# A decoder layer on eight cores: the second norm in smaller steps, the front's downs and the load order rearranged

### What is the reference?

```python
mods = c_act @ w_ada[l] + b_ada[l]            # 9 x 1024: shift, scale, gate for three sub-layers
u = modulate(h, sh1, sc1)
f = swiglu(u, ffn1_w1, ffn1_w3, ffn1_w2)      # (silu(u @ w1) * (u @ w3)) @ w2, D_FF = 2816
h = layer_norm(ALPHA * h + 0.5 * (1 + gt1) * f, ln1_g, ln1_b)
u = modulate(h, sh2, sc2)
z = u @ w_in + b_in                           # q, k, v and the pool channels
y = concat([attention(z), pool(z)]) @ w_out + b_out
h = layer_norm(ALPHA * h + (1 + gt2) * y, ln2_g, ln2_b)
u = modulate(h, sh3, sc3)
f = swiglu(u, ffn2_w1, ffn2_w3, ffn2_w2)
h = layer_norm(ALPHA * h + 0.5 * (1 + gt3) * f, ln3_g, ln3_b)
```

### What does the change do?

In ffn1's front, chunks 4 to 7 of the reduction are taken one at a time over the two first panels and both tiles, instead of in pairs; the downs of block 1 come ahead of the first product of block 2, whose high and low parts move behind the second tile of block 1 on ScalarE and VectorE. In LOADS, d3 comes ahead of w5, w7 ahead of a9 and d6, and d6 behind a9; two ada rows are taken in block 3 instead of block 4. At the second layer norm, the normalised rows are written, transposed and modulated in three steps (256, 256, 512 columns) instead of two halves, and split into high and low as chunks 0, 1, 2-3, 4-5, 6-7; the first 256 columns are transposed into bank 3. One filler matmul behind these transposes is gone.

```diff
-    ... ("A", 3, 1): 2, ("A", 4, 1): 2, ("A", 4, 2): 4, ...
+    ... ("A", 3, 1): 2, ("A", 3, 2): 2, ("A", 4, 2): 4, ...
...
 LOADS = (
-    "d0 w2 d1 w3 a4 d2 w4 w5 d3 a5 w6 d4 a6 a7 d5 a8 a9 d6 w7 w8 d7 w9 a10 d8 w10 a11 d9 a12 "
+    "d0 w2 d1 w3 a4 d2 w4 d3 w5 a5 w6 d4 a6 a7 d5 a8 w7 a9 d6 w8 d7 w9 a10 d8 w10 a11 d9 a12 "
...
+        NORM_STEPS = (((0, 4), (4, KC)), ((0, 4), (4, KC)), ((0, 2), (2, 4), (4, KC)))
+
+        def normed(l, k):
+
+            at_bank = 3 if l == 2 and k < 2 else NORM_BANKS[l][k // 4]
+            return ps[:, at_bank, k % 4 * P:(k % 4 + 1) * P]
...
             def norm_transposes(l, tile):
-                for k in range(KC):
-                    if k % 4 == 0:
-                        pe.wait_ge(n_ok, 2 * l + k // 4 + 1)
-                    mm = pe.transpose(ps[:, NORM_BANKS[l][k // 4], k % 4 * P:(k % 4 + 1) * P], h[tile][:, k * P:(k + 1) * P], ident)
-                    if k % 4 == 3:
-                        mm.then_inc(nt_done, 1)
+                steps = NORM_STEPS[l]
+                for n, (k0, k1) in enumerate(steps):
+                    pe.wait_ge(n_ok, 2 * l + n + 1)
+                    for k in range(k0, k1):
+                        mm = pe.transpose(normed(l, k), h[tile][:, k * P:(k + 1) * P], ident)
+                    mm.then_inc(nt_done, 1)
...
-            first_panels(1, 1)
-            for q in (2, 3):
+            first_panels(1, 2, 4)
+            for k in range(KC // 2, KC):
                 for w in range(FIRST):
-                    first_panels(w, q)
+                    first_panels(w, k, k + 1)
             for tile in range(2):
                 gated_transposes(tile)
             down(0)
             gated_transposes(2)
             down(1)
             gated_transposes(3)
+            down(2)
+            down(3)
             up(4)
-            down(2)
             up(5, 0, 4)
             gated_transposes(4)
             up(5, 4, KC)
-            down(3)
...
             norm_transposes(2, OWN)
-            stay_busy(2, 1)
...
-                up(e, 0, 4, U3 if i == 0 else None)
-                if i > 0:
+                if i == 0:
+                    up(e, 0, 2, U3, per=1)
+                    up(e, 2, KC, U3 + 1)
+                else:
+                    up(e, 0, 4)
                     gated_transposes(e - 1)
-                up(e, 4, KC, U3 if i == 0 else None)
+                    up(e, 4, KC)
...
@@ scalar @@
-            high_part(2, 0, 4)
             gated_high(2)
             for j in range(2):
                 w2_high(1, j)
             gated_high(3)
+            high_part(2, 0, 4)
...
@@ vector @@
+            def last_input(k0, k1):
+
+                u = tmp[:, k0 * P:k1 * P].rearrange("p (k n) -> p k n", n=P)
+                x_h, x_l = u_hi[:, OWN, k0:k1], u_lo[:, OWN, k0:k1]
+                done = k1 if k1 <= 2 else k1 // 2 + 1
+                dve.wait_ge(u32_ok, 3 * KC + k1)
+                dve.tensor_copy(x_h, u).then_inc(uh_ok, 1)
+                dve.wait_ge(uh_ok, 2 * KC + done)
+                dve.tensor_tensor(x_l, u, x_h.bitcast(f32), ALU.subtract).then_inc(u_ready, 1)
...
-                for cols in halves:
+                for k0, k1 in NORM_STEPS[l]:
+                    cols = slice(k0 * P, k1 * P)
                     dve.tensor_scalar(x[:, cols], x[:, cols], mean_var[:, 0:1], rstd, ALU.subtract, ALU.mult).then_inc(n_ok, 1)
...
-            low_part(dve, 2, 0, 4)
             gated_low(2)
             w2_low(1, 0, 2)
             gated_low(3)
+            low_part(dve, 2, 0, 4)
...
             norm_stats(2)
             normalise(2)
+            last_input(0, 1)
+            last_input(1, 2)
+            last_input(2, 4)
             low_part(dve, G0, 2, 3)
-            input_parts(2, OWN, 0, 2)
+            last_input(4, 6)
             low_part(dve, G0, 3, 4)
-            input_parts(2, OWN, 2, 4)
+            last_input(6, 8)
             low_part(dve, G0 + 1, 0, 4)
```

More of the change, by code:

```diff
@@ L159 @@
 U1, U2P, U2O, U3 = 0, 8, 12, 16
+U3_ALL = U3 + KC // 2 + 1
 def above(eng, sem, n):
@@ L473, in bank, with up @@
                 return ps[:, up_bank(e)]
-            def up(e, k0=0, k1=KC, base=None):
+            def up(e, k0=0, k1=KC, base=None, per=2):
                 f, i, tile, w = step(e)
@@ L479, in up @@
                     pe.wait_ge(g_ok, e - 3 if e < FRONT + 2 else e - 1)
-                mm = panel_product(bank(e), w, tile, k0, k1, base, first=tile == PREV or f == 1)
+                mm = panel_product(bank(e), w, tile, k0, k1, base, per, first=tile == PREV or f == 1)
                 if k1 == KC:
@@ L569, in _, with first_panels @@
             stay_busy(TR + 1, 4)
-            def first_panels(w, q):
+            def first_panels(w, k0, k1):
                 for tile in range(2):
-                    mm = panel_product(bank(2 * w + tile), w, tile, 2 * q, 2 * q + 2, U1, per=1, first=tile == PREV)
-                    if q == EARLY - 1:
+                    mm = panel_product(bank(2 * w + tile), w, tile, k0, k1, U1, per=1, first=tile == PREV)
+                    if k1 == KC:
                         mm.then_inc(up_done, 1)
-            first_panels(0, 0)
-            first_panels(0, 1)
+            first_panels(0, 0, 2)
+            first_panels(0, 2, 4)
             stay_busy(0, 2)
-            first_panels(1, 0)
+            first_panels(1, 0, 2)
             stay_busy(0, 2)
-            first_panels(1, 1)
-            for q in (2, 3):
+            first_panels(1, 2, 4)
+            for k in range(KC // 2, KC):
                 for w in range(FIRST):
-                    first_panels(w, q)
+                    first_panels(w, k, k + 1)
             for tile in range(2):
@@ L793, in modulate @@
                     act.wait_ge(z_done, 1)
[L794 to L798, removed]
+                for n, (k0, k1) in enumerate(NORM_STEPS[l]):
+                    act.wait_ge(nt_done, 2 * l + n + 1)
+                    for k in range(k0, k1):
+                        act.activation(tmp[:, k * P:(k + 1) * P], normed(l, k), ACT.Identity,
+                                       bias=coef[:, sub, 1, k:k + 1], scale=coef[:, sub, 0, k:k + 1]).then_inc(u32_ok, 1)
             def residual(l):
                 act.wait_ge(keep_ok, 5)
-                act.wait_ge(u_ready, (U2O, U3)[l - 1] + KC // 2)
+                act.wait_ge(u_ready, (U2O + KC // 2, U3_ALL)[l - 1])
                 for k in range(KC):
-                    act.activation(turned[:, k], ps[:, NORM_BANKS[l][k // 4], k % 4 * P:(k % 4 + 1) * P], ACT.Identity,
+                    act.activation(turned[:, k], normed(l, k), ACT.Identity,
                                    bias=keep[:, l - 1, 1, k:k + 1], scale=keep[:, l - 1, 0, k:k + 1]).then_inc(turned_ok, 1)
@@ L1052, in norm_stats @@
                 dve.wait_ge(gate_ok, (2, 2, 4, 5)[l])
-                dve.wait_ge(u_ready, (U2P, U2O, U3, U3 + KC // 2)[l])
+                dve.wait_ge(u_ready, (U2P, U2O, U3, U3_ALL)[l])
                 before = PARTS_BEFORE[l]
```

### Where does the old version spend its time?

One profiled execution on the slowest core, in us unless ns is written; L12 is line 12 of the kernel. 1 busy time (PEld: TensorE's weight loads), 2 busy tenths in 40 slices (PEclk: granted clock), 3 DMA queues, 4 the chain that ended last, 5 costly groups with the idle time before them and its releaser, 6 DMA issues.

```text
span 391.7 us, 4476 instructions; the slowest of 8 cores (387.1 to 391.7 us)
## 1 busy us (share of the span) xinstructions
PE 356.2 (91%) x1636; PEld 282.1 (72%) x1636; DVE 316.5 (81%) x501; ACT 196.8 (50%) x307; POOL 8.0 (2%) x17
## 2 busy tenths in 40 slices
PE   3437999999899999899999999999899999999992
PEld 1315677888688888688888887885577888887862
DVE  0557887691949975979799999998899989987976
ACT  2118247242443544424452573658479677777310
POOL 0000010000000000000000011000000000000011
PEclk9986999999999999999999999999999999999998
DMA  7999999999999999989899999899899999999941
GB/s 202 313 305 340 337 326 337 334 315 322 328 338 305 313 320 333 335 296 330 288 307 288 332 348 308 322 288 338 287 300 336 331 341 342 342 335 342 346 163 55
DMA packets 14359, 121.10 MB, mean 309 GB/s; under 512 B 1425, under 2 KB 2577, under 8 KB 6530
## 3 DMA queue, kind: packets, MB, share of 16 engines
q1 hardware_dynamic: 13586, 118.10, 91.0%
q0 software_dynamic: 752, 2.73, 2.2%
HBM read 120.29 MB, written 0.52 MB: 308 GB/s over the span
## 4 chain that ended last, share of the span: by engine, by line
PE 54%; DMA 25%; DVE 15%; SPq 2%; issue 1%; ACT 1%; POOL 1%; DVEq 0%; ACTq 0%
DMA piece<-ada 15%; PE ps L467 10%; PE ps L469 10%; PE ps L468 10%; PE ps L514 6%; PE ps L516 6%; PE ps L515 6%; DMA w_raw<-down 5%; DMA raw<-up 5%; DVE low L363 4%; DVE piece L989 4%; PE ps L512 2%; DVE w_lo L967 1%; PE ps L493 1%; PE ps L658 1%
## 5 line engine op out<-in xcount | busy, mean ns | idle before, releaser
L467 PE MATMUL ps<-high,u_hi 128*128 128x512 f32 (+1 forms) x296 | 119.8, 405 | 11.8 <-DVE low L363 10.8
L363 DVE TENSOR_TENSOR low<-raw,high 128x1024 fp32r<-128x1024 f32 (+1 forms) x100 | 115.4, 1199 | 10.7 <-ACT high L765 10.1
L469 PE MATMUL ps<-high,u_lo 128*128 128x512 f32 (+1 forms) x296 | 115.6, 390 | 0.0
L468 PE MATMUL ps<-low,u_hi 128*128 128x512 f32 (+1 forms) x296 | 115.4, 390 | 0.0
L765 ACT ACTIVATE high<-raw 128x1024 fp32r<-128x1024 f32 (+1 forms) x100 | 97.7, 1039 | 6.0 <-DMA raw<-up 6.0
L989 DVE SCALAR_TENSOR_TENSOR piece<-piece,c_row 128x1024 f32<-128x1024 f32 x72 | 84.8, 1220 | 17.6 <-DMA piece<-ada 17.6
L467 PEld LDWEIGHTS ps<-high,u_hi 128*128 128x128 f32 x296 | 56.2, 190 | 25.7 <-DVE low L363 12.1
L469 PEld LDWEIGHTS ps<-high,u_lo 128*128 128x128 f32 x296 | 56.0, 189 | 11.9
L468 PEld LDWEIGHTS ps<-low,u_hi 128*128 128x128 f32 x296 | 56.3, 190 | 10.6 <-issue 0.5
L967 DVE TENSOR_TENSOR w_lo<-w_raw,w_hi 128x1024 fp32r<-128x1024 f32 x34 | 40.1, 1220 | 19.1 <-ACT w_hi L772 19.1
L514 PE MATMUL ps<-w_hi,gt_hi 128*128 128x512 f32 (+1 forms) x142 | 51.9, 366 | 1.8 <-DVE gt_lo L976 1.7
(11 more groups left out here) (124 smaller groups left out, 259.2 us busy)
## 6 DMA issues: line engine op xcount, KB each, us to landing
raw<-up SPq DMA_DIRECT2D x22, 2048.0 KB, 22.7
piece<-ada SPq DMA_DIRECT2D x18, 2048.0 KB, 17.4
w_raw<-down SPq DMA_DIRECT2D x17, 1024.0 KB, 13.7
raw<-w_in SPq DMA_DIRECT2D x2, 2048.0 KB, 16.9
raw<-w_out SPq DMA_DIRECT2D x2, 2048.0 KB, 14.1
third_raw<-down SPq DMA_DIRECT2D x3, 1024.0 KB, 17.4
piece<-down SPq DMA_DIRECT2D x2, 1024.0 KB, 24.6
h<-x_rows SPq DMA_DIRECT2D x2, 512.0 KB, 11.4
```

The lines of the kernel that those rows point to most:

```text
L363: eng.tensor_tensor(low[s][:, k, 0:n], raw[s][:, k, 0:n], high[w % HIGH][:, k, 0:n].bitcast(f32), ALU.subtract).then_inc(low_ok, 1)
L467: pe.matmul(out, x_h, high[hs][:, k, 0:n], start=(k == 0), stop=False)
L468: pe.matmul(out, x_h, low[ls][:, k, 0:n], start=False, stop=False)
L469: mm = pe.matmul(out, x_l, high[hs][:, k, 0:n], start=False, stop=(k == last))
```

### How long did it take before?

| | |
|---|---|
| median of 3 runs | 390.95 us (389.59, 390.95, 409.71) |
| the profiled execution | 393.47 us, span of its slowest core 391.7 us |
| spans of the eight cores | 387.1 to 391.7 us, granted clock 0.981 to 0.985 |
| busy | PE 356.2 us (91%), DVE 316.5 (81%), ACT 196.8 (50%), POOL 8.0 (2%) |
| loaded | 121.10 MB, mean 309 GB/s; ada 18 x 2048 KB, up 22 x 2048 KB, down 22 x 1024 KB |
| chain that ended last, by engine | PE 54%, DMA 25%, DVE 15% |

### What did the forecast say?

In front and middle, TensorE is nearly always busy and load order decides the few remaining waits. Terms -0.5, +1.7 and +0.2, partly taken up by vanishing waits, gave about +1 on 390.95: predicted 391.8 us, range 388.4 to 395.2.

### What happened to the run time?

Change in run time: +1.4%.

| | before | after |
|---|---|---|
| median of all four runs | 390.27 us | 395.35 us |
| the three runs that count | 388.64 to 390.95 us | 394.65 to 395.47 us |
| spans of the cores, profiled execution | 387.1 to 391.7 us | 389.1 to 393.4 us |

The ratio after to before is 1.0138, 95% interval 1.0087 to 1.0190: slower by 5.4 us (1.38%), between 3.4 and 7.4. The profiled execution of before took 393.47 us, more than any of its three timed runs that count, so the two profiles stand only 1.7 us apart in span, and single cores mislead.

A forecast was written before the change was run, and what follows sets the result against it.

The forecast's parts named there:

- The downs of blocks 0 and 1 are the same work in another place: ffn1's front: moving these downs changes no work; the front as a whole was counted to win 0 to 0.5 us.
- Taking the front's last chunks one by one: ffn1's front: can win only TensorE's idle there, 0.34 and 0.20 us, so 0.5 us.
- The front's next wait, for the ada row when its load lands: Front: VectorE starts the ada row at 102.67 when its load lands, unchanged by the new order; gains meet this wait.
- d6 lands at about 151.1: Seventh w2 of ffn1, now behind panel w7, lands then; before, its landing started ScalarE at 144.24.
- the DVE chain 1.5 to 2 us later: ffn1: w7's high part starts at about 153 instead of 151.16, and the DVE chain behind moves with it.
- w7 was to come 9 us sooner: ffn1's load list: panel w7, which landed at 151.16 before, comes some 9 us sooner.
- the prediction's term of 1.7: Load list: +1.7 us in the sum for late d6 and the later DVE chain, the largest term.
- The norm, 0 to +0.3 us: Second norm: first product about 1 us earlier, given back by added steps and splits, about 0.3 us.
- waits that vanish: Whole kernel: vanishing waits partly take up the summed terms, leaving about +1 us on 390.95.
- within 2%: Whole kernel: time after within 2% of before, chance 0.93.
- The way to a slower end that the prediction named: Block 6: late d6 holds back its silu and gated transposes, a second stall per tile, some 6 us more, 397 us.
- The fourth w2 sooner: Front's loads: the fourth w2 comes one panel sooner, but the ada piece still ends the wait.

### Why was the prediction right and wrong?

**Measured outcome and its main cause.** The kernel became slower by 1.38% (5.4 us, 3.4 to 7.4). The main cause is the front's new order, which took the cover from VectorE's work: it gives TensorE four new waits for VectorE, 2.8 us together. The second is the load list, which makes one w2 (d6, the seventh of the first feed-forward layer) late. Together they are the whole loss that the times can tell: with the front's order and the load list both put back, the kernel took 1.0004 times the time of before (0.9954 to 1.0053), although the new norm and the single chunks were still in it. The front's order alone, in the kernel before, took 392.75 us in its one run, 2.1 us over 390.62, with its cores' spans 2.9 us longer in the mean. Panel w7 ahead of the ada piece a9 and of d6, alone, cost 2.5 us (1.0065, 1.0019 to 1.0111). The norm adds 0.8 us in the trace. By the times that sums to 5.4 us (2.1 + 2.5 + 0.8); that it meets the measured 5.4 so well is in part luck, as each term has an error of a microsecond or two.

**"The downs of blocks 0 and 1 are the same work in another place", 0 to 0.5 us for the front: this step failed.** The work is the same, its cover is not. Before, block 1's downs ran on TensorE while VectorE made the low parts, ada rows and w2 parts of block 2. Taken first, they put off the first silu of block 2 by 6.6 us (19.65 against 13.06 us after the first gated transposes), VectorE idled 6.50 us for it instead of 3.31, and then TensorE waited 0.70, 0.70 and 0.44 us for VectorE. The product of block 2, in turn, had covered VectorE's low part of block 1's w2: without it, the first of the moved downs waits 0.92 us. (These figures are from the front's order alone; with the whole change the four waits are 0.93, 0.72, 0.70 and 0.45.) On all eight cores the idle between 85 and 112 us is 1.86 to 1.91 us after; in the mean it was 0.58 in the profile of before, and 0.13 in that of the kernel with w7 alone moved, which has the old front. Nor could the parts' new place be had alone: with TensorE's old order it left TensorE 2.77 us idle before block 2's first product and cost 1.14%. The prediction counted only what a new order could win, and did not follow VectorE and ScalarE, whose lists were changed in the same lines.

**Taking the front's last chunks one by one wins at most 0.5 us: right in the mechanism.** The waits for u_lo, 0.34 and 0.20 us in the profile of before, are gone. With the two costly parts put back, the idle of 45 to 70 us was 0.71 us on every core, all of it one other wait. It was 1.56 us in the mean in the profile of before and 0.93 in that of the kernel with w7 alone moved, so the gain lies between 0.2 and 0.9 us and depends on the execution. It is hidden by the losses.

**The front's next wait, for the ada row when its load lands: it went away.** The prediction had VectorE waiting at 102.67 us for a landing, as the place where any gain is lost. After, VectorE takes that row at 103.76 without a wait for a landing, and TensorE never waits between 94.30 and 112 us. That the late front left the piece time to land is the likely reason, and not shown by itself.

**"d6 lands at about 151.1", the DVE chain 1.5 to 2 us later: right in mechanism and near in size.** d6 was taken at 150.16 on the slowest core (144.24 before), after a wait of 5.08 to 8.05 us on the eight cores, before 0.65 to 3.30. The product that started at 160.05 us in the chain of before starts at 161.70 after; that difference also holds the late front, so the load list is better judged by TensorE's idle in 140 to 165 us, which fell from 1.28 to 0.10 us in the mean with the list and the ada rows put back. One step in it was wrong: w7 was to come 9 us sooner. It was issued only 2 us sooner (130.32 against 132.31), for in the new order it got the slot that a9 had, which an ada piece gives back late. The list therefore brought the price without the gain. The move of w7 alone cost 2.5 us (0.7 to 4.3); the prediction's term of 1.7 lies in that interval.

The Trainium skill, "DMA: Bandwidth & Descriptors", section "Two DMAs through the same engine are not ordered", says that within one queue of one DMA engine descriptors start in order. The traces agree: with 4 MB issued in the 4 us ahead of it instead of 2 MB, the 1 MB of d6 took 16.4 instead of 12.3 us from its issue.

**The norm, 0 to +0.3 us: the direction right, the size too small.** The stretch from the first normalised columns to the first gt_lo takes 16.23 instead of 15.44 us, and 15.43 with the old norm put back: 0.8 us. The prediction priced only the added steps and splits, at 0.3 us. In the rows the third normalising step adds about 0.3 us and the fifth split about 0.35 (the first two chunks take 1.05 us instead of 0.69). The rest is a wait of 0.30 us for ScalarE that it did not have: a low part used to run on VectorE while the transposes and ScalarE worked, and now comes after the first splits. These three come to a little over the 0.8 us; gaps between instructions give some back.

**Time and range.** The prediction's terms, -0.5, +1.7 and +0.2, sum to +1.4 us; it lowered that to about +1 for "waits that vanish", with no row for them. That was short of 5.4 us by the front (2.1 against -0.5), by the list (2.5 against 1.7), by the norm (0.8 against 0.2) and by this discount. The median of 395.35 us lies just above the range's end at 395.2, and "within 2%" held. The way to a slower end that the prediction named, a second stall through d6's silu with some 6 us more, shows in the run with w7 alone: on one of the cores that waited longest, TensorE stood 1.71 us before gated transposes that followed the late d6, then 0.64 and 0.70 us, 3.1 us in all.

**What stays open.** The fourth w2 sooner and the two ada rows in block 3 were only put back together with w7. The front's order alone rests on one run and its trace. With w7 alone moved, TensorE's idle in 140 to 165 us rose by 1.4 us (0.64 to 2.04), less than the 2.5 us of the times, though within their interval. The stretch of 112 to 140 us with a DMA share of 0.88 appears with the front's order (0.85 with it alone, 0.98 with w7 alone), and no run shows that it costs anything.

### What carries over to other kernels?

Where engines run in program order, work that another engine's chain does not need is cover for that chain: before moving it ahead, ask what then runs beside that chain, and when the first instruction that feeds the chain will start. When a load is put ahead of another, price the one that is pushed back by the bytes before it, look up which buffer the promoted one now waits for, and look at what stands behind the late one in its consumer's list. Read all cores: here the waits of the same length on each were waits between engines, the scattered ones hung on transfers, and the slowest cores of the two profiled executions stood only 1.7 us apart, where the times differ by 5.4. List the single waits too, for a mean that stays the same (1.56 and 1.65 us) can be an old wait gone and a new one come.

### What did the runs show of the hardware?

A short wait cost more than its length. In the kernel where only block 2's high and low parts were moved, TensorE idled 2.77 us before block 2's first product on each of the eight cores. On core 2 the granted clock was 0.95 in the mean from 66 to 70 us and then 0.62 from 70 to 74 us, part of it at 1.2 instead of 2.4 GHz. There its matmuls started 0.43 us apart (71.00, 71.42) instead of 0.22 (73.31, 73.53), and it did 13 in those 4 us, where the next 4 us had 19. That is about 1.5 us more, an estimate from the clock (0.38 x 4 us). With the wait it comes to 4.3 us, near the 1.14% by which this kernel was slower. Core 0 of the kernel before shows the same once: after a wait of 2.00 us that ended at 50.68 us, the granted clock was 0.50 from 52 to 54 us. The Trainium skill, "TensorE: Matmul & The Clock Gate", section "Part 1: The HAM clock gate", says that the clock depends on how busy the engine has been, with 1.2 GHz after idling; the trace agrees. The waits of 0.4 to 0.9 us in the kernel with the front's order moved left the clock at 1.00.
